# Choosing the experts with broadcast operands, and two moves in the start of the expert stage

**Profile.** How to read it: one execution, slowest core, us unless ns; L and a number is a source line. 1 busy time by engine, 2 the same in 40 slices (tenths; PEclk the granted TensorE clock), 3 DMA queues, 4 the chain that set the end, 5 groups by cost and what they waited for, 6 DMA issues and landing times.

```text
span 845.8 us, 13891 instructions
## 1 busy us (share of the span) xinstructions
PE 819.0 (97%) x5383; PEld 714.3 (84%) x5383; DVE 553.9 (65%) x782; ACT 435.5 (51%) x583; POOL 171.8 (20%) x147
## 2 busy tenths in 40 slices
PE   9999999999999999999999989899999999999993
PEld 8999997887788999999997776678888888888882
DVE  4234675565575433333334588699999999999976
ACT  4322234665565422222231125477787878787754
POOL 0196220221222000000000552611111121110102
PEclk9999999999999999999999997999999999999997
DMA  9322204821321222222233627999999999999983
GB/s 322 153 100 100 96 30 127 299 98 31 121 94 45 94 94 93 92 87 82 86 133 110 200 87 237 409 422 397 383 388 399 400 399 390 382 400 399 401 223 101
DMA packets 38298, 179.80 MB, mean 213 GB/s; under 512 B 3929, under 2 KB 11769, under 8 KB 24120
## 3 DMA queue, kind: packets, MB, share of 16 engines
q1 hardware_dynamic: 32864, 159.65, 49.4%
q0 software_dynamic: 5376, 19.57, 8.3%
q10 hardware_dynamic: 16, 0.03, 0.0%
HBM read 165.08 MB, written 16.89 MB: 215 GB/s over the span
## 4 chain that ended last, share of the span: by engine, by line
PE 88%; DVE 5%; DMA 3%; issue 1%; ACT 1%; DVEq 0%; POOL 0%; SPq 0%; POOLq 0%; ACTq 0%
PE ps L1232 7%; PE ps L1233 7%; PE ps L1234 7%; PE ps L1651 7%; PE ps L1652 7%; PE ps L1653 7%; PE ps L1116 5%; PE ps L1117 5%; PE ps L1118 5%; PE ps L1678 3%; PE ps L1680 3%; PE ps L1679 3%; PE ps L1338 2%; PE ps L1514 2%; PE ps L1512 2%; PE ps L1513 2%
## 5 line engine op out<-in xcount | busy, mean ns | idle before, releaser
L2204 DVE TENSOR_TENSOR elo<-eraw,ehi 128x2048 fp32r<-128x2048 f32 x96 | 218.1, 2291 | 22.4 <-ACT ehi L933 20.5
L933 ACT ACTIVATE ehi<-eraw 128x2048 fp32r<-128x2048 f32 x96 | 183.0, 1916 | 25.7 <-PE ps L1653 14.5
L1651 PE MATMUL ps<-ehi,xethi 128*128 128x512 f32 x256 | 102.6, 401 | 2.0 <-DVE elo L2204 1.3
L1652 PE MATMUL ps<-ehi,xetlo 128*128 128x512 f32 x256 | 100.9, 394 | 0.0
L1653 PE MATMUL ps<-elo,xethi 128*128 128x512 f32 x256 | 100.9, 394 | 0.0
L1232 PE MATMUL ps<-xhi,whi 128*128 128x260 f32 x256 | 72.7, 284 | 0.0
L1116 PE MATMUL ps<-xhi,whi 128*128 128x260 f32 x256 | 72.4, 283 | 0.0
L1117 PE MATMUL ps<-xhi,wlo 128*128 128x260 f32 x256 | 72.4, 283 | 0.0
L1982 DVE TENSOR_TENSOR wlo<-late,whi 128x1792 fp32r<-128x1792 f32 (+1 forms) x15 | 32.3, 2151 | 61.2 <-ACT whi L866 60.4
L1233 PE MATMUL ps<-xhi,wlo 128*128 128x260 f32 x256 | 72.3, 282 | 0.0
L1234 PE MATMUL ps<-xlo,whi 128*128 128x260 f32 x256 | 72.3, 282 | 0.0
(11 more groups left out here) (392 smaller groups left out, 2087.7 us busy)
## 6 DMA issues: line engine op xcount, KB each, us to landing
eraw<-w_gate_in SPq DMA_DIRECT2D x32, 1024.0 KB, 22.7
eraw<-w_up_in SPq DMA_DIRECT2D x32, 1024.0 KB, 23.3
eraw<-w_down_in SPq DMA_DIRECT2D x32, 1024.0 KB, 24.7
raw<-wz_in SPq DMA_DIRECT2D x7, 1024.0 KB, 5.3
late<-wm_in SPq DMA_DIRECT2D x8, 896.0 KB, 4.4
late<-wm_in SPq DMA_DIRECT2D x7, 704.0 KB, 4.0
fraw<-wm_in SPq DMA_DIRECT2D x8, 512.0 KB, 3.6
late<-wo_in SPq DMA_DIRECT2D x4, 1024.0 KB, 4.8
```

What stands on the lines that cost most here:

```text
L933: ac.activation(ehi[s % 3][:, :], eraw[s][:, :], ACT.Copy).then_inc(ehi_ok, 1)
L1651: pe.matmul(ps[:, bank, :], hi[:, k, :], ehi[s[j]][:, w], start=k == 0, stop=False)
L1652: pe.matmul(ps[:, bank, :], lo[:, k, :], ehi[s[j]][:, w], start=False, stop=False)
L2204: ve.tensor_tensor(elo[s % 3][:, :], eraw[s][:, :], ehi[s % 3][:, :].bitcast(F32), ALU.subtract)\
```

**Timings so far.**

- time, median of 3: 845.09 us (844.88 to 845.22)
- profiled execution: 847.63 us, its span 845.8 us
- TensorE busy: 819.0 us (97%)
- VectorE busy: 553.9 us (65%)
- ScalarE busy: 435.5 us (51%)
- GpSimd busy: 171.8 us (20%)
- TensorE busy, 487 to 518 us: 27.31 of 31 us, granted clock 0.84
- TensorE busy, 523 to 538 us: 11.19 of 15 us, granted clock 1.00
- TensorE busy, 538 to 552 us: 14.00 of 14 us, granted clock 0.88
- TensorE busy, 600 to 800 us: 50.00 of each 50 us, granted clock 1.00

**Task.**

```python
h = _layer_norm(ALPHA * x + m @ wo, g1, b1)
...
g_prob = jax.nn.softmax(hf @ w_group + b_group, axis=-1)
g_top_p, g_top = lax.top_k(g_prob, 1)
e_logits = jnp.einsum('td,dge->tge', hf, w_router) + b_router
e_logits = jnp.take_along_axis(e_logits, g_top[:, :, None], axis=1)[:, 0]
e_top_v, e_top = lax.top_k(e_logits, 2)
wts = jax.nn.softmax(e_top_v, axis=-1) * g_top_p
...
for e in range(16):
    hid = jax.nn.silu(h @ w_gate[e]) * (h @ w_up[e])
    y = y + combine[:, e:e + 1] * (hid @ w_down[e])
...
return _layer_norm(ALPHA * h + f, g2, b2)
```

**Patch.** In the choice of experts, two `tensor_scalar` instructions with a column of one value per partition become `tensor_tensor` instructions with that column broadcast over four elements, and the copy of the two found indices from unsigned integers to float32 is left out: the comparison reads the integers. The second gather no longer waits for the first one's landing, and a copy of rows within DRAM moves from behind the second gather to behind the third. VectorE makes the low half of the second weight piece behind the low halves of the first expert's rows instead of ahead of them.

```diff
-        where8, first2 = at("where8", TAIL + 1216, [TR, 8], mybir.dt.uint32), at("first2", TAIL + 1248, [TR, 2])
+        where8 = at("where8", TAIL + 1216, [TR, 8], mybir.dt.uint32)
...
                 link(ve.tensor_reduce(best4, groups4, AX.X, ALU.max))
-                ve.tensor_scalar(gd[:, t, :], groups4, best4, None, ALU.subtract).then_inc(gd_ok, 1)
+                ve.tensor_tensor(gd[:, t, :], groups4, best4.broadcast_to([TR, 4]), ALU.subtract).then_inc(gd_ok, 1)
                 link(ve.scalar_tensor_tensor(gk[:, :], groups4, best4, order4[:, :], ALU.is_lt, ALU.max))
                 link(ve.tensor_reduce(gi[:, t:t + 1], gk[:, :], AX.X, ALU.min))
-                link(ve.tensor_scalar(gk[:, :], order4[:, :], gi[:, t:t + 1], None, ALU.not_equal))
+                link(ve.tensor_tensor(gk[:, :], order4[:, :], gi[:, t:t + 1].broadcast_to([TR, 4]), ALU.not_equal))
...
                 link(ve.max_index(where8[:, :], top8[:, t, :], em[:, :]))
-                link(ve.tensor_copy(first2[:, :], where8[:, 0:2]))
                 link(ve.tensor_tensor(picks[:, :, t, :],
                                       con[0:TR, C_I16:C_I16 + 16].rearrange("p (c e) -> p c e", c=1).broadcast_to([TR, 2, NE]),
-                                      first2[:, :].rearrange("p (c a) -> p c a", a=1).broadcast_to([TR, 2, NE]), ALU.is_equal))
+                                      where8[:, 0:2].rearrange("p (c a) -> p c a", a=1).broadcast_to([TR, 2, NE]), ALU.is_equal))
...
             esplit(0, 0, True)
-            esplit(1, 1, True)
             ve.wait_ge(slot_ps, 2)
...
                   .then_inc(lo_ok, 1)
+            esplit(1, 1, True)
             esplit(2, 2, True)
...
                 if c == 1:
-                    gp.wait_ge(xe_in[0], 16)
                     gp.wait_ge(f_init, 16 * (TT - 1))
...
             for c in range(NE):
                 gather(c)
-                if c == 1:
+                if c == 2:
                     gp.dma_start(f_dram[T - TR:T, :], h_dram[T - TR:T, :]).then_inc(f_init, 16)
```

**Forecast.** TensorE, gapless behind 570 us, was taken as the bound, so handover savings reach the end if the weight stream keeps up. Choice 6.0, second gather 4.5, low halves 0: 10.5, kept as 10, giving 835.0 us (833.2 to 839.5).

**Effect.** The kernel needs nearly the same time, 0.21% less.

The changed kernel takes 843.83 us (median of 20 runs, 841.8 to 845.7), the kernel before 845.52 us (20 runs, 844.44 to 847.0): ratio 0.9979, 95% interval 0.9972 to 0.9985, that is 1.7 us faster where 10 were forecast. The two profiled executions lie differently against these: the 847.63 us of the kernel before is above all of its 20 runs, the 843.22 us after is near the median.

A forecast was written before the change was run, and what follows sets the result against it.

The forecast's parts named there:

- the choice of experts: First cost, at the handover from projection to experts: shorter VectorE waits in the choices save 6.0 us in sum.
- the second gather: Second cost, at the start of the experts: issued 3.5 us earlier, it ends TensorE's wait and half clock, saving 4.5 us.
- less 0.5: Taken off the 10.5 us sum, keeping 10, since expert 1 then has less reserve in its split pieces.
- the broadcast forms would take 0.2 us beside GpSimd: In the choice of experts: the replacement instructions expected at about 0.2 us, where the old took 2.22 and 2.11 us.
- other VectorE forms ran beside GpSimd at 0.2 us: Evidence for the choice of experts: other VectorE forms took 0.2 us beside GpSimd, so the replacements should too.
- 3.3 for the gap: Ahead of the last tile's transposes: the sum on its second half begins 3.3 us earlier, closing TensorE's 3.69 us gap.
- 1.7 for the clock: Behind TensorE's gap: small logit matmuls and transposes no longer slowed by the clock's fall, 1.7 us more.
- the last choice: The last choice of experts loses 0.8 us of waiting and a copy of 0.2 us: 1.0 us.
- 1.8 of half clock behind it: Behind TensorE's 2.67 us wait for the second gather: some matmuls at half clock, about 1.8 us to be saved.
- as long as the weight stream keeps up: Condition for the expert stage: what is saved at the handover reaches the end in full if the weight stream keeps up.
- The moved low half: At the first expert's start: the second weight piece comes some 2 us later, just in time, worth 0.
- The other side: Slower case, chance 0.02: broadcast forms wait; late second piece and interleaved gathers delay the first expert 2 to 3 us, 848 us.

**Why the prediction was wrong.**

It said 835.0 us (833.2 to 839.5), from 6.0 us by the choice of experts and 4.5 us by the second gather, less 0.5. Measured was 843.83 us, 1.7 us below the kernel before (ratio 0.9979, interval 0.9972 to 0.9985). The main cause is that VectorE's broadcast instructions wait for GpSimd as the old ones did, so that the choice alone gave 0.8 us of its 6.0; the second gather alone gave 0.3 us of its 4.5, and 1.3 us once the weight stream was made lighter.

**The step that failed most: the broadcast forms would take 0.2 us beside GpSimd.** Two VectorE instructions of four elements, with a column of one value per partition, took 2.1 to 2.2 us under GpSimd's work, and the forecast took it that with the column broadcast over the four elements they would take 0.2 us. They wait as the column forms did. In the changed kernel an instruction of four elements that starts at 501.48 us, under a GpSimd addition that runs until 503.69, ends at 503.71. Its neighbour, a `scalar_tensor_tensor` that the change left as it was, starts at 498.91 and ends at 501.25 with GpSimd's multiply (501.23). In the kernel before that neighbour took 0.21 us where GpSimd was at work, since it came right behind an instruction that had waited, in the gap between two GpSimd instructions (it started at 501.61, GpSimd's ran until 501.67 and from 501.75). Forms that did run beside GpSimd at 0.2 us read at most one tensor from SBUF: under a GpSimd instruction from 491.13 to 493.53 us the logits' own instruction, with PSUM, a column and one tensor as inputs, took 0.23 us, and the reduction of one tensor 0.16 us. So the evidence "other VectorE forms ran beside GpSimd at 0.2 us" mixed two kinds of instructions, and the replacements belong to the kind that waits. The count of tensors does not explain the old form, which reads one tensor and a column and waited too (2.22 us).

The Trainium skill, SBUF — State Buffer, section "Who interferes with whom", says that "A DVE instruction with two SBUF inputs contends with a GpSimd instruction that reads SBUF" (DVE is VectorE), and that of the two the one that issues second is blocked until the first finishes. The trace agrees: GpSimd's multiply of 2.38 us reads two SBUF tensors, and the two-tensor instruction that started under it at 498.91 us ended with it.

**This is the main cause of the outcome, and it was measured.** With the choice changed alone the kernel took 0.9990 of the time of before (0.9981 to 0.9999): 0.8 us, where 6.0 were forecast. TensorE's idle time ahead of the last tile's transposes (the gap, below) was 3.69 us before and still 3.17. With GpSimd's norm instructions cut to one column in the changed kernel, so that nothing was there to wait for, the same VectorE instructions took 0.16 to 0.21 us, TensorE's gap fell from 3.14 to 0.35 us, and the time fell by another 3.6 us (839.84 us; ratio 0.9957). So the waits are worth something, though how much is not shown cleanly, as that kernel leaves out GpSimd's work too. The forecast had put 5.8 us on them (3.3 for the gap, 1.7 for the clock, 0.8 in the last choice). One part of that did not come: the kernel ran at half clock from 515.4 to 525.7 us, a little later than before instead of not at all. That the change would remove the waits was the larger error.

**The end of TensorE's gap ahead of the last tile's transposes would give the clock back: this hung on the step above.** The gap of 3.69 us became 3.14. In the changed kernel's profiled execution the clock fell at about 509.8 us instead of 508.2, and the logit matmuls took 1.71 us instead of 2.84; in three others with the new choice (that choice alone, the changed kernel with the low half back, and with the lighter stream) they ran at half clock, 2.84 us, as before. The last choice was forecast to lose 1.0 us. In the changed kernel it took 3.8 us (510.30 to 514.13), 3.3 before, as two other two-tensor instructions now waited 1.17 and 0.83 us; in those three others it took 3.1 us, 0.2 less than before, which is the length of the copy that was left out.

**The second gather: right on TensorE's wait, wrong on what reaches the end.** The forecast was 4.5 us: 2.7 of waiting and 1.8 of half clock behind it. With the second gather issued early and nothing else, TensorE got from the last tile's transposes to the rows of expert 2 in 44.2 us instead of 48.8, and its wait was gone. The 1.8 us hang on the execution: another one, of a kernel that is the same as before up to there, needed 46.7 us without the change. The kernel gained 0.3 us (ratio 0.9996, 0.9987 to 1.0004). The step that failed is "as long as the weight stream keeps up": it does not. Where TensorE set the pace an expert took 17.83 us, where the stream did 18.55, at a DMA share of 1.02; in the trace of the kernel before ScalarE never waits for a piece from 560 to 800 us, so pieces landed ahead of their use. With TensorE 4.6 us earlier that reserve was used up at 697 us, ScalarE waited 15.5 us in 23 waits for pieces, and the last 13 experts took 3.4 us longer (236.86 us against 233.47; this execution was the slowest of its kernel). With half a megabyte less to load for each expert the waits were gone and the 13 experts took 233.50 us. The forecast looked at TensorE without gaps behind 570 us and took it for the limit; the DMA share of 1.02 beside it was the second one.

**In the whole change the gather's part was lost in two ways.** In executions with a mean granted clock of 0.987 or more the stream held it back, by a grouping made after the runs: their median was 843.8 us with the full stream and 841.7 us with the lighter one, and 844.6 us for the kernel before with either. In the others the lighter stream gave nothing (843.8 and 844.6 us), and what is seen there is the clock: the profiled execution with the lighter stream (clock 0.985) had 17.1 us at half clock from 503 to 560 us, where that of the second gather alone had 10.2. The stretch of 6.8 us at the start of the experts, worth 2.5 us, was not in the forecast. What makes the clock fall there stays open. Over all executions the whole change gave 2.1 us with the lighter stream, and 1.7 with the full one.

**The moved low half was forecast at nothing, and nothing was seen.** VectorE makes the low half of the second weight piece later in the changed kernel. With it moved back the ratio was the same, 0.9979 (0.9970 to 0.9988), which leaves room for 0.8 us either way; the list of gathered rows and the transposes for expert 1 lay 16.1 us apart both ways. The other side, in which the broadcast forms would wait as before, was named in the forecast as what could make it wrong, but priced at 848 us with a delay by the two gathers; the first gathered rows were transposed 18.5 us behind the last tile's transposes with the early second gather and 18.6 us without it (526.96 - 508.47, 527.33 - 508.69), so the gathers made no such delay. In two traces of the whole change, with the low half back and with the lighter stream, it was 20.5 us, with TensorE at half clock ahead of those transposes.

**What to carry to other kernels.**

An instruction that takes ten times its usual time and ends when another engine's instruction ends is most likely waiting for that engine, and cutting that engine's instruction short shows whether it is; before another form is put in its place, look for that form started in the middle of such an instruction, not in the gap behind one, and count the tensors that it reads from SBUF. Shortening GpSimd's instructions removed the wait for every form here; moving them was not tried.

Where TensorE is busy throughout and the DMA share is at 1.0 as well, compare both paces per unit of work (here 17.83 and 18.55 us for an expert): time gained for TensorE at the start can be lost again to the slower one.

A gain that is smaller than the spread of single executions (here some 2.5 us) should be followed by distances within a trace and by medians, not by the difference of two spans. A distance within a trace moves with the clock as well (48.8 and 46.7 us for the same work here), and executions set apart by their granted clock can show a second limit that the median over all hides.

**What the runs showed of the hardware.**

- A VectorE instruction of four elements per partition took 0.16 to 0.22 us alone and up to 2.35 us where it read two SBUF tensors and started under a GpSimd `tensor_tensor` of 104x1024 elements (2.38 to 2.40 us). A `tensor_reduce` of one SBUF tensor took its 0.16 us beside the same instruction. A `tensor_scalar` of 104x4 elements waited too (2.22 us), one of 104x1 elements did not (0.27 us at 491.81 in the kernel before, under a GpSimd instruction from 491.57 to 493.97).
- The place and the sum of TensorE's half clock in a stretch of small matmuls differ between executions of kernels that are the same up to there: 508.2 to 518.5 and 539.0 to 542.4 us in one, 508.4 to 515.2 and 525.4 to 528.9 us in the other.
- Weight pieces of 1 MB with gathers and scatters beside them ran at 392 to 404 GB/s over stretches of 50 us from 600 to 800 us, at a DMA share of 1.02. The Trainium skill, HBM Reference, section "Specifications (TRN2)", gives about 425 GB/s for a core that streams alone; in the trace of the kernel before the weight pieces with the gathers and scatters beside them reached 418 and 422 GB/s over stretches of 14 and 18 us at the start of the experts (538 to 552 and 552 to 570 us). No run here has a stream alone.
